# Units of one, two or three experts on TensorE's column groups, in a mixture-of-experts layer

### What does this kernel compute?

```python
def moe(h, p):
    x2 = h.reshape(-1, h.shape[-1])                     # (384, 1024)
    ...                                                 # gates: (384, 64), six nonzero per token
    def expert(acc, e):
        wg, wu, wd, ge = e                              # (1024, 256), (1024, 256), (256, 1024)
        y = (jax.nn.silu(x2 @ wg) * (x2 @ wu)) @ wd
        return acc + ge[:, None] * y, None
    routed, _ = lax.scan(expert, jnp.zeros_like(x2), (p['expert_wg'], p['expert_wu'], p['expert_wd'], gates.T))
    shared = (jax.nn.silu(x2 @ p['shared_wg']) * (x2 @ p['shared_wu'])) @ p['shared_wd']
    return (routed + shared).reshape(h.shape)
```

### Which lines change?

The 32 experts of the middle ranks get 64 slots each and the 20 of the lowest ranks 32 slots each. Ten units hold one expert of the middle and two of the lowest; eleven hold two of the middle; twelve hold one. That is 33 units in place of 38. A unit of three uses four groups of 32 columns, of which the middle expert has two. The order is the four fixed units and then three, two, one, in turn, as long as each kind lasts. The steps on VectorE that turn ranks into slot addresses are extended.

```diff
-N_STATIC, N_SINGLE = 4, 12
-N_PAIR = (E_N - N_SINGLE) // 2
-N_UNIT = N_SINGLE + N_PAIR
+N_STATIC, N_SINGLE, N_MID, N_SMALL = 4, 12, 32, 20
+N_TRIPLE = N_SMALL // 2
+N_PAIR = (N_MID - N_TRIPLE) // 2
+N_UNIT = N_SINGLE + N_TRIPLE + N_PAIR
...
+    mid, small = N_SINGLE, N_SINGLE + N_MID
+    second = mid + N_TRIPLE + N_PAIR
+    kinds = {"S": [(r,) for r in range(N_STATIC, N_SINGLE)],
+             "T": [(mid + t, small + t, small + N_TRIPLE + t) for t in range(N_TRIPLE)],
+             "P": [(mid + N_TRIPLE + k, second + k) for k in range(N_PAIR)]}
     plan = [(r,) for r in range(N_STATIC)]
-    single, pair = N_STATIC, 0
-    while pair < N_PAIR:
-        for _ in range(3):
-            if pair < N_PAIR:
-                plan.append((N_SINGLE + pair, N_SINGLE + N_PAIR + pair))
-                pair += 1
-        if single < N_SINGLE:
-            plan.append((single,))
-            single += 1
+    while any(kinds.values()):
+        for kind in "TPS":
+            if kinds[kind]:
+                plan.append(kinds[kind].pop(0))
...
-            own(dve.tensor_scalar(base, ps[:, 0, 320:384], N_SINGLE + N_PAIR - 0.5, float(64 * N_UNIT - N_PAIR),
+            ranks_b = ps[:, 0, 320:384]
+            own(dve.tensor_scalar(base, ranks_b, N_SINGLE + N_TRIPLE + N_PAIR - 0.5, float(64 * N_UNIT - N_PAIR),
                                   ALU.is_gt, ALU.mult))
-            own(dve.tensor_tensor(base, base, ps[:, 0, 320:384], ALU.add))
-            own(dve.tensor_scalar(cap, ps[:, 0, 320:384], N_SINGLE - 0.5, -64.0, ALU.is_gt, ALU.mult))
+            own(dve.tensor_tensor(base, base, ranks_b, ALU.add))
+            own(dve.tensor_scalar(cap, ranks_b, N_SINGLE + N_MID - 0.5, float(N_PAIR - N_MID), ALU.is_gt, ALU.mult))
+            own(dve.tensor_tensor(base, base, cap, ALU.add))
+            own(dve.tensor_scalar(cap, ranks_b, N_SINGLE + N_MID + N_TRIPLE - 0.5, float(32 * N_UNIT - N_TRIPLE),
+                                  ALU.is_gt, ALU.mult))
+            own(dve.tensor_tensor(base, base, cap, ALU.add))
+            own(dve.tensor_scalar(cap, ranks_b, N_SINGLE - 0.5, -64.0, ALU.is_gt, ALU.mult))
+            own(dve.tensor_scalar(capsm, ranks_b, N_SINGLE + N_MID - 0.5, -32.0, ALU.is_gt, ALU.mult))
+            own(dve.tensor_tensor(cap, cap, capsm, ALU.add))
...
+            def parts_of(at):
+
+                if len(at) == 2:
+                    return [(i, slice(64 * i, 64 * i + 64)) for i in range(2)]
+                return [(i, slice(32 * g, 32 * g + 32)) for g, i in enumerate((0, 0, 1, 2))]
...
                 for c in range(KC):
-                    for i in range(2):
-                        r = slice(64 * i, 64 * i + 64)
+                    for i, r in parts_of(at):
                         ins = mm(ps[r, 2 + n % 2, :], xgT[m % 2][:, c, r], s13(at[i] % NSLOT)[:, c, :],
                                  c == 0, c == KC - 1)
...
                     for c in range(2):
-                        for i in range(2):
-                            r = slice(64 * i, 64 * i + 64)
+                        for i, r in parts_of(at):
                             ins = mm(ps[r, 5 + hf, :], hidT[n % 2][:, c, r],
                                      sd(at[i] % NSLOT)[:, c, hf * 512:(hf + 1) * 512], c == 0, c == 1)
```

More of the change, by code:

```diff
@@ L406, in program @@
         pmain, pdif = (a.rearrange("p (t e) -> p t e", t=TT) for a in (rk(456, 192), rk(648, 192)))
+        capsm = pmain[:, 0, :]
         vals = rk(840, 48).rearrange("p (t s w) -> p t s w", t=TT, s=N_STATIC)
@@ L716, in _ @@
             for i in range(2):
-                pool.wait_ge(sem(f"d_sc{i}"), 16 * (N_UNIT // 2))
+                pool.wait_ge(sem(f"d_sc{i}"), 16 * ((N_UNIT + 1 - i) // 2))
             with pool.If(flag > 0):
```

### What did one profiled run look like?

One profiled execution on the slowest core, in us unless ns is written; L12 is line 12 of the kernel. 1 busy time (PEld: TensorE's weight loads), 2 busy tenths in 40 slices (PEclk: granted clock), 3 DMA queues, 4 the chain that ended last, 5 costly groups with the idle time before them and its releaser, 6 DMA issues.

```text
span 1108.1 us, 16999 instructions
## 1 busy us (share of the span) xinstructions
PE 947.8 (86%) x6853; PEld 497.1 (45%) x6853; DVE 350.9 (32%) x749; ACT 228.3 (21%) x475; POOL 167.9 (15%) x173
## 2 busy tenths in 40 slices
PE   4799999879998999999799797978798787978864
PEld 1464454458886854554333342323333232333322
DVE  1105486866455643552111111101111011101117
ACT  2212544323241412311111111111111011101102
POOL 0001005311160100017121110111101110111000
PEclk9898999999898999989899898989899898989888
DMA  9972550000313044516979999999999999999636
GB/s 373 392 299 76 190 195 1 0 2 4 123 49 118 4 166 199 231 49 262 390 296 420 424 424 420 421 415 382 423 357 417 360 424 370 390 391 373 268 141 276
DMA packets 49984, 291.35 MB, mean 263 GB/s; under 512 B 13616, under 2 KB 15680, under 8 KB 29280
## 3 DMA queue, kind: packets, MB, share of 16 engines
q1 hardware_dynamic: 38048, 270.72, 60.8%
q0 software_dynamic: 11856, 19.52, 4.8%
HBM read 287.64 MB, written 24.00 MB: 281 GB/s over the span
## 4 chain that ended last, share of the span: by engine, by line
PE 50%; DMA 35%; DVE 9%; issue 2%; POOL 1%; ACT 1%; SPq 1%; DVEq 0%; POOLq 0%; ACTq 0%
PE ps L1676 45%; DMA arena<-in_w 28%; PE ps L1679 5%; DMA arena<-expert_rows 2%; DMA arena<-in_w_in 2%; POOL slot_lists L703 1%; DMA arena<-in_w_ada 1%; DMA adarow<-h_scratch,arena 1%; DVE arena L1167 1%; DMA arena<-slot_lists 1%; DVE arena L1455 1%; DVE arena L1396 1%; DVE arena L426 1%; DVE arena L1433 0%; DVE arena L1257 0%
## 5 line engine op out<-in xcount | busy, mean ns | idle before, releaser
L1676 PE MATMUL ps<-arena 64*64 64x32 f32 (+9 forms) x5576 | 750.4, 375 | 100.7 <-DMA arena<-in_w 72.7
L1676 PEld LDWEIGHTS ps<-arena 64*64 64x64 f32 (+3 forms) x5576 | 356.7, 154 | 428.4 <-issue 360.9
L1499 DVE TENSOR_TENSOR arena<-arena,ps 128x256 f32<-128x256 f32 x41 | 17.2, 421 | 364.3 <-ACT arena L1025 364.3
L1679 PEld LDWEIGHTS ps<-const,arena 128*128 128x128 f32 x509 | 64.2, 173 | 54.2 <-issue 46.4
L1025 ACT ACTIVATE arena<-ps 128x256 f32<-128x256 f32 x41 | 15.7, 383 | 350.6 <-PE ps L1676 350.6
L1679 PE MATMUL ps<-const,arena 128*128 128x128 f32 x509 | 83.0, 294 | 2.9 <-DVE arena L1140 0.9
L688 POOL DMA_INDIRECT expert_rows<-arena x19 | 18.9, 997 | 238.1 <-DVE arena L1517 237.7
L688 POOL DMA_INDIRECT expert_rows<-modrow,arena x19 | 19.1, 1007 | 210.6 <-DVE modrow L1517 210.3
L1167 DVE SCALAR_TENSOR_TENSOR arena<-ps,col,arena 128x127 f32<-128x127 f32 (+1 forms) x60 | 24.9, 414 | 66.2 <-ACT arena L794 64.2
L1676 PE MATMUL ps<-arena,small 128*32 128x512 f32 x192 | 29.1, 698 | 14.6 <-DMA arena<-in_w_ada 14.5
L1676 PE MATMUL ps<-arena,const 128*128 128x384 f32 (+1 forms) x60 | 20.9, 498 | 16.2 <-DMA arena<-expert_rows 15.4
(11 more groups left out here) (230 smaller groups left out, 617.1 us busy)
## 6 DMA issues: line engine op xcount, KB each, us to landing
arena<-in_w SPq DMA_DIRECT2D x64, 2048.0 KB, 28.0
arena<-in_wd SPq DMA_DIRECT2D x64, 1024.0 KB, 29.0
arena<-in_w_ada SPq DMA_DIRECT2D x24, 1024.0 KB, 6.5
arena<-expert_rows SPq DMA_DIRECT2D x6, 1536.0 KB, 14.6
arena<-in_w_in SPq DMA_DIRECT2D x3, 2048.0 KB, 20.6
arena<-in_w_out SPq DMA_DIRECT2D x8, 512.0 KB, 5.3
arena<-mod_scratch SPq DMA_DIRECT2D x8, 512.0 KB, 7.7
arena<-in_w_in SPq DMA_DIRECT2D x1, 3072.0 KB, 23.0
```

The costliest lines, as they stand in the source:

```text
L1499: dve.tensor_tensor(hid[n % 2], sgl[n % 2], ps[:, 2 + n % 2, FF:2 * FF], ALU.mult).then_inc(sem("hid"), 1)
L1676: return pe.matmul(out, lhsT, rhs, start=start, stop=stop, skip_group_check=True)
L1679: return pe.transpose(out, in_, ident[0:n, 0:n])
```

### What were the times without the change?

| | before |
|---|---|
| median of 3 runs | 1102.24 us (1101.24 to 1110.58) |
| span of the profiled execution | 1108.1 us |
| TensorE busy | 947.8 us, 86% of the span |
| granted TensorE clock, mean | 0.935 of full speed |
| VectorE, ScalarE, GpSimd busy | 350.9, 228.3, 167.9 us |
| DMA | 291.35 MB, mean 263 GB/s |
| chain that ended last | PE 50%, DMA 35%, DVE 9% |

### Faster or slower?

New time over old: 0.9906, so faster.

The changed kernel takes 1095.89 us (median of four runs, 1095.27 to 1099.25). With a fourth run beside it, the kernel before has a median of 1106.41 us (1101.24 to 1110.86). The ratio is 0.9906, 95% interval 0.9879 to 0.9933: 0.94% faster, some 10 us.

The account below looks back on a forecast made before the run. The prediction took the DMA engines, not TensorE, to bound the kernel from about 600 to 1040 us. From 1102 us it took 8 off for uneven rows, added 3 for held weight slots and 1 for VectorE: 1098 us, range 1084 to 1113.

Parts of the forecast that it names:

- DMA bounds the kernel where the change acts, and the freed TensorE time is off the path: From about 600 to 1040 us: DMA engines bound, not TensorE; some 10 us of TensorE work per removed unit wins nothing.
- Four groups of 32 columns overlap, so a triple costs what a pair does: Gate and up matmuls: some 4.5 conditioning matmuls overlap, so a triple needs 7 to 11 us against 22 us of loads.
- Uneven rows over the DMA engines; five fewer units give back perhaps 8 us: Gathers and scatters: the first slots of every unit are always full; five fewer units give back perhaps 8 us.
- What can be won is part of the dips in the DMA rate: 600 to 1040 us: dips to 301 or 356 GB/s; at 425 throughout, the stretch would be 27 us shorter.
- A triple holds three of five weight slots, 3 us given back: Weight loads: slots stay held until a triple's up matmuls end, two loads stay behind it; about 3 us given back.
- The extra VectorE steps ahead of the first gather cost 1 us: Before the first gather, whose 9.61 us TensorE waits for: five more small VectorE steps add about 1 us.
- The tail stays: After the last load: 13.36 us of matmuls and what follows stay a pair's.
- the sum, 4 us less: Whole kernel: 1102 - 8 + 3 + 1 = 1098 us.

### Why the prediction came out where it did

The main cause of the outcome, 0.94% faster: in nearly every gather and scatter the DMA engine with rows 0 to 3 and 32 to 35 has eight valid rows (fewer only where a unit's first expert has under 36 tokens), and the five units that are gone take 63 rows, 9.9 us at 0.1565 us a row, off it in the stretch of loads, from some 562 us to the last packet of gate and up weights; that stretch became 11.5 us shorter (484.3 to 472.8). That it is the rows of this engine and the two like it is shown both ways. With still 38 units, but the two halves swapped in the 13 later pairs, so that it has 79 rows less, the kernel before became 1.3% faster (1094.04 us). With ten extra scatters that put eight rows each on the three busiest engines, the changed kernel went back to the time of before (1106.38 us); the same ten on the three least busy engines cost nothing (1095.78 us).

Point by point:

- *DMA bounds the kernel where the change acts, and the freed TensorE time is off the path.* Right. TensorE was busy 59 us less and waited 45 us more for weights. Leaving a quarter of the experts' gate and up matmuls out of the kernel before, 43 us of TensorE, gave nothing (ratio 1.0012).
- *Four groups of 32 columns overlap, so a triple costs what a pair does.* Right: 7.00 us, against 7.09 for a pair and 6.87 for a lone expert.
- *Uneven rows over the DMA engines; five fewer units give back perhaps 8 us.* The mechanism was right, the size a little low: 9.9 us by the rows, 11.5 us in the stretch.
- *What can be won is part of the dips in the DMA rate.* Right in part. Over the stretch of loads the mean rate rose from 397 to 402 GB/s, 1.2%, and the stretch became 2.4% shorter; it also moved 1.2% fewer bytes (190.0 MB in place of 192.4). The dips did not go away. In a dip the engines that are ahead have run dry and wait for the busiest one, so what counts is that engine's work and not the rate of all together.
- *A triple holds three of five weight slots, 3 us given back.* This step failed. TensorE's wait before a triple did grow, to some 10 us and once to 15.0, but the last DMA engine still had work: from 600 us on, it finished each load at most 1.5 us later, counted from the load before, than that load's own packets take. The stretch less the busiest engine's rows is 405.8 us with triples and 407.5 without.
- *The extra VectorE steps ahead of the first gather cost 1 us.* This step failed too. There are six of them, not five, and the gather behind them started at 538.53 us in place of 538.52; the stretch of loads began at 562.2 us in place of 562.9. Of the 9.61 us that the prediction took for TensorE's wait, TensorE sat idle for 7.3.
- *The tail stays.* Nearly: 59.0 us against 60.3.

So the sum, 4 us less, was some 6 us short: the rows were put too low, and two prices were charged that nobody paid. That its 1098 us lies only 2.1 us from the measured 1095.89 is partly luck: it started from 1102.24 us, the median of three runs, and with more runs the kernel before has medians of 1106 to 1108 us, so the low start made up for most of the low gain. A first reading of the dealing, four rows to each of the 16 engines in turn, was wrong as well: it made rows 0 and 64 share an engine, and counting the second expert's slots from row 127 down, which should then have won 1.5 to 3.2%, won nothing (ratio 1.0000).

### What carries over to other kernels?

Where a stream of loads and indirect DMAs share the DMA engines, count the valid rows of each engine, not the bytes of all: a load has landed when the busiest engine is through. Padding at fixed rows piles the work on the same few engines in every transfer (here 491 valid rows on one engine and 12 on another in the stretch of loads); to move which rows are padded (here: swapping the halves of the 13 later pairs) took no unit and no DMA away and won as much as five units fewer. And where the rate of all dips, as here to 301 GB/s, the busiest engine may still be at work: look at the spread of the engines' completions.

### What did the runs show of the hardware?

- Rows that are out of bounds are nearly free: they appear as packets of 4 bytes and 7 to 9 ns, so eight empty rows take an engine some 0.07 us by these times (an estimate), and eight valid rows 1.25 us.
- The lag of the last engine behind the first grew over the first 15 gate and up loads of the stretch to 20 us, and then stayed at 18 to 23, about three experts' loads of 7.38 us; with triples it was 14 at most. That the five slots stop the engines that are ahead is the likely reason; it was not tried.
- The first weight load of the stretch moved its first packet 0.97 us after its issue (561.88 to 562.85 us before, 561.19 to 562.16 after).
